# Compressing the sample cache: two neighbouring rows from three products in place of four

## The chip, the cores and the metric

The kernel runs on one core of a Trainium2 chip. The metric is the device time of one execution in microseconds (us). The engines are TensorE (PE in the rows; PEld is its weight load), VectorE (DVE), ScalarE (ACT), GpSimd (POOL) and SyncE (SP), which only issues transfers here. A measurement is the median of several runs.

## The reference, cut to what matters

One step of a two-layer decoder for two groups of requests: a prompt of 512 tokens, and 8 sample requests of 4 new tokens with 2048 cached positions each. In every layer an attention branch reads compressed keys and values. Compressing works on chunks of 16 cache rows: each chunk is multiplied by a weight A (first half of `w1`) and by a weight B (second half), and a hidden row is A of one chunk plus B of the next:

```python
def _compress(rows, pe, w1, b1, w2):
    n = length // CMP_STRIDE                                   # 2048 // 16 = 128 chunks
    ch = rows[:, :n * CMP_STRIDE].reshape(bsz, n, CMP_STRIDE, N_KV, HEAD_DIM)
    ua = jnp.einsum('bnshd,sdf->bnhf', ch + pe[:CMP_STRIDE, None, :], w1[:CMP_STRIDE])
    ub = jnp.einsum('bnshd,sdf->bnhf', ch + pe[CMP_STRIDE:, None, :], w1[CMP_STRIDE:])
    hid = jax.nn.gelu(ua[:, :-1] + ub[:, 1:] + b1)
    return jnp.einsum('bnhf,fd->bnhd', hid, w2)
```

It is done for keys and values, 2 heads, 8 requests and 2 layers, all in float32. The position terms `pe` are folded into the bias. The new tokens of a sample request don't fill a chunk, so only the cached 2048 rows count.

## The kernel before

It is written by hand, engine by engine: each engine runs its own list of instructions in order, and semaphores join them (`sem("compressed")` and the like; `after` gives the count to wait for). Nothing is rearranged by a scheduler.

A layer goes through the input projections (`project`, `project_rows`), the compression, the attention (`prompt_attention`), the output projection and the channel mixer. The compression of a layer has nine units, `compressed_units`: sample requests 0 to 6, the prompt (`cmpp`), and sample request 7. In the text, unit 6 is request 6, and the last unit is request 7.

For a sample unit, GpSimd starts four indirect transfers (L1141) that gather 2 MB of cache rows into one of three slots of the tile `ar` (`av(n)`). It does so in `cache` when the unit three before has been read (`freed`), which is when the `compressed` signal of that unit's second call comes. VectorE turns the slot in 32x32 blocks, in place, one instruction for the keys and one for the values (`turn_chunks`, L1780, signal `chunks_turned`).

TensorE then runs `product(u, v)` (L492), a call for keys (v = 0) and one for values (v = 1). A call has 8 steps `sp` over the rows of a chunk; each step multiplies all 256 columns (2 heads x 128 chunks) by A (L508) and again by B (L509). Both go into the same bank of PSUM, taken from a pair (`"acc"`), at columns that differ by one, so the sum of A of a chunk and B of the next arises there. ScalarE's `compress` (L1362) reads it with the bias through the activation Gelu into `hid`, which holds one unit only, and signals `hidden`. TensorE's `compress2` (L522) is the second layer; `compress` on TensorE calls it for unit x - 1 between the two calls of unit x, and for the last unit at the end. VectorE's `second_layer` (L1965) copies its results out; for the prompt unit it first replicates the hidden rows (`hidrep`, signal `hidden_rep`), for which the second half of `compress2` waits.

Some of the samples' attention runs between the units by `CMP_PARTS`: after unit 4 the scores of requests 0 to 3, after unit 5 their sums over heads ("group"), after unit 6 their values, for which TensorE turns the weights and VectorE copies them (`copy_ts`, L1692).

Where the code stands in the loops sets the order. VectorE's loop was:

```python
for x, u in enumerate(us):
    if x:
        second_layer(us[x - 1])
    if x + 2 < len(us):
        turn_chunks(us[x + 2])
    if x == len(us) - 1:
        second_layer(u)
    if x in CMP_PARTS:
        sample_cmp(*CMP_PARTS[x])
```

Of the kernel before, what the change touches and what calls it, by code (L numbers as in the profile page):

```python
# [23 lines left out]
P = 128  # L24
# [128 lines left out]
def hybrid_step(nc, I, O, known=None):  # L153
    ctx = ExitStack()
    with ctx:
# [27 lines left out]

        WG = P + 24
# [44 lines left out]
        pc_s, pc_p = h4[:, 1024:1280], h4[:, 1280:1536]  # L229
        hidrep = h4[:, 512:768].rearrange("p (h c) -> p h c", h=2)  # L230
# [134 lines left out]
        def _(pe):  # L365
# [124 lines left out]
            def compress(l, us):  # L490

                def product(u, v):  # L492
                    n = load_no[u]
                    hb = take((u, "hid", v), "acc")
                    pe.wait_ge(sem("chunks_turned"), after("chunks_turned", (u, v)))
                    for s4 in range(4):
                        for e in range(2):
                            sp, first = 2 * s4 + e, (s4, e) == (0, 0)
                            if u[1] == "cmp":
                                x = av(n).rearrange("p (c s v h e j) -> p v s e h c j", c=4, s=4, v=2, h=2, e=2)[:, v, s4, e]  # L500
                                o = pst[:, hb, 0:258].rearrange("p (h c) -> p h c", h=2)
                                oa, ob = (o[:, :, k:k + P].rearrange("p h (c j) -> p h c j", j=32) for k in (1, 0))
                                xa, xb = x, x
                            else:
                                x = av(n)[:, 0:1024].rearrange("p (s v h e j) -> p v s e h j", s=4, v=2, h=2, e=2)[:, v, s4, e]
                                oa = ob = pst[:, hb, 0:2 * (NCP - 1)].rearrange("p (h c) -> p h c", h=2)
                                xa, xb = x[:, :, 0:NCP - 1], x[:, :, 1:NCP]
                            nc.tensor.matmul(oa, w1[:, v, sp, :], xa, start=first, stop=False, skip_group_check=True)  # L508
                            i = nc.tensor.matmul(ob, w1[:, v, 8 + sp, :], xb, start=False, stop=sp == 7, skip_group_check=True)  # L509
# [597 lines left out]
        def _(po):  # L1107
# [48 lines left out]
            for l in range(DEPTH):  # L1156
# [7 lines left out]
                po.wait_ge(sem("ov2_zeroed"), now("ov2_zeroed"))  # L1164
                po.wait_ge(sem("projected"), after("projected", (l, "kv", "c1")))
# [141 lines left out]
        def _(ac):  # L1307
# [54 lines left out]
            def compress(u, prev):  # L1362
                nch = NCH if u[1] == "cmp" else NCP
                for v in range(2):
                    ac.wait_ge(sem("compressed"), after("compressed", (u, v)))
                    ac.wait_ge(sem("b1_ready"), after("b1_ready", u[0]))
                    b = psk((u, "hid", v))
                    if prev:
                        ac.wait_ge(sem("compressed2"), after("compressed2", (prev, v)))
# [974 lines left out]
```

## Time and profile before

| | us |
|---|---|
| median of 3 runs (2201.88 to 2205.96) | 2201.99 |
| span of the profiled execution | 2202.8 |
| TensorE busy in it | 2077.3 |
| VectorE / ScalarE / GpSimd busy | 954.2 / 461.2 / 504.8 |
| compression stage of layer 0, from 200 to 329 us | 129 |
| compression stage of layer 1, from 1278 to 1408 us | 130 |

The rows come from one execution that the hardware profiler recorded; its span is its first to its last instruction. In a row of the timeline stand the start, the length, the engine, the line of the code, the instruction, out<-in by tile names, the shapes and the count of records that were merged. A float32 product is recorded as two, with two weight loads. Matmuls overlap, so the distance between two starts tells what one costs, and its length doesn't.

### The profile page before, as it was taken

Reading aid. Unit: us, or ns where it says so; the run is one execution under the profiler, and the core shown is the slowest. Engines: PE = TensorE matmul, PEld = TensorE weight load, DVE = VectorE, ACT = ScalarE, POOL = GpSimd, SP = SyncE. Lnnn points to the kernel's source line nnn. Section 1 sums busy time; section 2 is a strip of 40 time slices with the busy share of each in tenths; the row PEclk is TensorE's granted clock in tenths of the full one; section 3 lists DMA queues with packets and bytes.
Section 4 is the critical chain, followed back from the end, with each engine's and each line's share of the span. In section 5 each row is a group of like instructions: output and inputs, shape, how many; then the busy total and the mean of one; then the engine's idle time right before and its main releaser. Section 6 shows DMA issues by size and latency. Waiting matters only on the chain.

```text
span 2202.8 us, 30665 instructions
## 1 busy us (share of the span) xinstructions
PE 2077.3 (94%) x11930; PEld 1670.3 (76%) x11930; DVE 954.2 (43%) x1945; ACT 461.2 (21%) x1034; POOL 504.8 (23%) x646
## 2 busy tenths in 40 slices
PE   7999996878999999999999999788889999999997
PEld 5789884545888888888887988654578888888885
DVE  3464326564255134144346723465524431532524
ACT  2340013223221011011225111122322211100111
POOL 2001212424213123033300022142331221321322
PEclk9999996879999999999999999877899999999998
DMA  8304432232222222223621053322402322222211
GB/s 274 94 1 164 134 129 96 100 138 57 62 84 77 77 77 79 77 77 95 179 74 33 21 201 124 154 99 94 125 1 77 96 77 77 77 82 72 83 42 46
DMA packets 246639, 205.24 MB, mean 93 GB/s; under 512 B 26808, under 2 KB 232352, under 8 KB 244064
## 3 DMA queue, kind: packets, MB, share of 16 engines
q1 hardware_dynamic: 231680, 126.13, 20.1%
q0 software_dynamic: 14816, 77.15, 9.7%
q8 instruction: 96, 1.57, 0.3%
q14 instruction: 47, 0.39, 0.1%
HBM read 197.09 MB, written 14.48 MB: 96 GB/s over the span
## 4 chain that ended last, share of the span: by engine, by line
PE 86%; DVE 9%; ACT 2%; issue 2%; DMA 0%; POOL 0%; DVEq 0%; SPq 0%; ACTq 0%
PE ps L388 47%; PE ps L880 23%; PE ps L508 5%; PE ps L509 5%; PE ps L569 2%; DVE ar L2067 1%; PE ps L557 1%; DVE ov L1840 1%; DVE ps L2013 1%; ACT ov L1500 1%; DVE wr L2067 0%; DMA ov<-in_x_prompt 0%; DVE ov L1852 0%; PE ps L597 0%; DVE ts L1692 0%
## 5 line engine op out<-in xcount | busy, mean ns | idle before, releaser
L388 PE MATMUL ps<-ov,wr 128*128 128x272 f32 x1024 | 240.7, 392 | 0.0
L880 PE MATMUL ps<-ar,w 128*128 128x272 f32 x960 | 226.5, 392 | 0.0
L388 PEld LDWEIGHTS ps<-ov,wr 128*128 128x128 f32 x1024 | 193.9, 190 | 39.5
L388 PE MATMUL ps<-hT,wr 128*128 128x272 f32 x896 | 212.7, 395 | 0.6 <-ACT ov L1432 0.6
L880 PEld LDWEIGHTS ps<-ar,w 128*128 128x128 f32 x960 | 182.4, 190 | 37.6
L388 PEld LDWEIGHTS ps<-hT,wr 128*128 128x128 f32 x896 | 171.1, 191 | 36.8 <-issue 1.4
L388 PE MATMUL ps<-ov,ar 128*128 128x272 f32 x768 | 180.1, 393 | 2.0 <-DVE hT L2055 2.0
L388 PEld LDWEIGHTS ps<-ov,ar 128*128 128x128 f32 x768 | 145.5, 190 | 32.1 <-issue 2.4
L508 PE MATMUL ps<-ar,w 128*128 128x256 f32 (+1 forms) x576 | 166.1, 370 | 0.0
L509 PE MATMUL ps<-ar,w 128*128 128x256 f32 (+1 forms) x576 | 164.6, 367 | 0.0
L388 PE MATMUL ps<-hT,ar 128*128 128x272 f32 x640 | 151.5, 393 | 0.8 <-ACT ov L1432 0.6
L1600 ACT ACTIVATE ar<-ps 128x272 f32<-128x272 f32 x120 | 47.6, 397 | 475.0 <-PE ps L880 475.0
L388 PEld LDWEIGHTS ps<-hT,ar 128*128 128x128 f32 x640 | 121.3, 190 | 27.1 <-issue 2.4
L1178 POOL TENSOR_SCALAR ov<-ov,sm 128x128 f32<-128x128 f32 (+3 forms) x92 | 94.8, 1044 | 169.1 <-DVE sm L2024 169.1
L1141 POOL DMA_INDIRECT ar<-in_cache_cmp_kv,idi x64 | 61.0, 953 | 264.6 <-PE ps L388 124.7
L509 PEld LDWEIGHTS ps<-ar,w 128*128 128x128 f32 x576 | 107.0, 190 | 13.2
L508 PEld LDWEIGHTS ps<-ar,w 128*128 128x128 f32 x576 | 105.3, 190 | 12.9 <-issue 0.8
L1238 POOL TENSOR_TENSOR ar<-ar 128x272 f32<-128x272 f32 x40 | 35.4, 884 | 347.4 <-ACT ar L1600 347.4
L388 PE MATMUL ps<-ar,w 32*32 32x128 f32 (+1 forms) x896 | 92.0, 522 | 5.3 <-DVE ar L2067 5.3
L1780 DVE STREAM_TRANSPOSE ar<-ar 128x2048 f32<-128x2048 f32 (+1 forms) x36 | 76.8, 2133 | 40.5 <-DMA ar<-in_cache_cmp_kv,idi 39.7
L1708 DVE RECIPROCAL ps<-ps 128x272 f32<-128x272 f32 x16 | 29.9, 1866 | 143.5 <-ACT ps L1338 143.5
L880 PE MATMUL ps<-hT,wr 128*128 128x272 f32 x352 | 87.8, 392 | 0.0
(359 smaller groups left out, 3082.2 us busy)
## 6 DMA issues: line engine op xcount, KB each, us to landing
wr<-in_ffn_w_in SPq DMA_DIRECT2D x53, 512.0 KB, 3.9
ar<-in_ffn_w_in SPq DMA_DIRECT2D x43, 512.0 KB, 3.8
wr<-in_ffn_w_down SPq DMA_DIRECT2D x27, 512.0 KB, 4.1
ar<-in_ffn_w_down SPq DMA_DIRECT2D x21, 512.0 KB, 4.1
ar<-in_cache_win_kv POOLq DMA_DIRECT2D x4, 2048.0 KB, 8.5
out_s_win<-in_cache_win_kv SPq DMA_DIRECT2D x16, 508.0 KB, 8.0
wr<-in_w_in SPq DMA_DIRECT2D x14, 512.0 KB, 3.6
ar<-in_w_in SPq DMA_DIRECT2D x12, 512.0 KB, 3.6
```

The source lines that it names most:

```text
L388: mm = lambda o, a, b, st, sp: nc.tensor.matmul(o, a, b, start=st, stop=sp)
L508: nc.tensor.matmul(oa, w1[:, v, sp, :], xa, start=first, stop=False, skip_group_check=True)
L509: i = nc.tensor.matmul(ob, w1[:, v, 8 + sp, :], xb, start=False, stop=sp == 7, skip_group_check=True)
L557: j = nc.tensor.transpose(pst[:, b, c * P:(c + 1) * P], p_slot(2 * n + h)[:, c * P:(c + 1) * P], ident)
L569: j = nc.tensor.matmul(pst[h * HD:(h + 1) * HD, b, g * P:(g + 1) * P], kvt[br][:, c, P + h * HD:P + (h + 1) * HD], tv(st[n, h])[:, k * P:( ...
L880: j = nc.tensor.matmul(pst[:, b + i, 0:TH], w[:, k, :], rhs(k), start=first and k == 0, stop=k == 3, skip_group_check=True)
L1141: po.indirect_dma_start(av(n)[:, c * 1024:(c + 1) * 1024], None, src, bass.IndirectOffsetOnAxis(ap=ixc, axis=0)).then_inc(sem(name), up(na ...
L1178: nc.gpsimd.tensor_scalar(pv, pv, sm[:, col:col + 1], None, ALU.mult).then_inc(sem("p_weighed"), up("p_weighed", (l, n, h)))
L1238: p(nc.gpsimd.tensor_tensor(r7, r7, r5, ALU.add))
L1600: act(part_of(x, i), pst[:, pair_bank[x] + bi, 0:TH], ACT.Copy).then_inc(sem("part_copied"), up("part_copied", (l, x, f, which)))
L1708: v(V.reciprocal(pst[:, b, 0:TH], pst[:, b, 0:TH]))
L1780: V.transpose(x[:, vv], x[:, vv]).then_inc(sem("chunks_turned"), up("chunks_turned", (u, vv)))
```

## The change

A hidden row 2m is A of chunk 2m plus B of chunk 2m + 1. Row 2m + 1 is A of chunk 2m + 1 plus B of chunk 2m + 2, which equals (A + B) of the sum of these two chunks, less A of chunk 2m + 2 and less B of chunk 2m + 1; and those two products are there already. So a call now has three groups of 8 products with 128 columns: B on the odd chunks into a bank of its own (`"one"`, signal `odd_done`), A on the even chunks, and A + B on the sums of neighbours.

GpSimd forms A + B once a layer into `w1_both`. VectorE forms the sums of neighbours (`pair_chunks`, into `both`, signal `chunks_paired`) and puts the rows together (`combine`: three adds, signal `combined`). ScalarE copies the odd product out of PSUM and applies Gelu to `hid` in place. The prompt unit is computed as before.

```diff
+        w1_both = ts[:, 512:2560].rearrange("p (v s f) -> p v s f", v=2, s=8)
+        h_low = hT[:, 0:4, :].rearrange("p k t -> p (k t)")
+        both = lambda v: h_low[:, v * 1024:(v + 1) * 1024]
...
                     pe.wait_ge(sem("chunks_turned"), after("chunks_turned", (u, v)))
+                    if u[1] == "cmp":
+                        x = av(n).rearrange("p (c s v h e m k) -> p v s e k h c m", c=4, s=4, v=2, h=2, e=2, k=2)[:, v]
+                        xx = both(v).rearrange("p (c s h e m) -> p s e h c m", c=4, s=4, h=2, e=2)
+                        ob = take((u, "odd", v), "one")
...
+                        for s4, e_, sp in steps:
+                            i = nc.tensor.matmul(of_b, w1[:, v, 8 + sp, :], x[:, s4, e_, 1], start=sp == 0, stop=sp == 7, skip_group_check=True)
+                        i.then_inc(sem("odd_done"), up("odd_done", (u, v)))
+                        for s4, e_, sp in steps:
+                            nc.tensor.matmul(of_a, w1[:, v, sp, :], x[:, s4, e_, 0], start=sp == 0, stop=sp == 7, skip_group_check=True)
+                        pe.wait_ge(sem("w1_summed"), after("w1_summed", l))
+                        pe.wait_ge(sem("chunks_paired"), after("chunks_paired", (u, v)))
+                        for s4, e_, sp in steps:
+                            i = nc.tensor.matmul(of_ab, w1_both[:, v, sp, :], xx[:, s4, e_], start=False, stop=sp == 7, skip_group_check=True)
+                        i.then_inc(sem("compressed"), up("compressed", (u, v), frees=[("a", n)]))
+                        return
...
+                po.wait_ge(sem("projected"), after("projected", (l, "kv", "w1")))
+                for vv in range(2):
+                    nc.gpsimd.tensor_tensor(w1_both[:, vv], w1[:, vv, 0:8], w1[:, vv, 8:16], ALU.add).then_inc(sem("w1_summed"), up("w1_summed", l))
                 po.wait_ge(sem("projected"), after("projected", (l, "kv", "c1")))
                 cache(l * A0 + NCMP + NA)
...
                     if u[1] == "cmp":
-                        act(hid_of(u, v), pst[:, b, 0:258].rearrange("p (h c) -> p h c", h=2)[:, :, 1:P],
-                              ACT.Gelu_apprx_tanh, bias=sm[:, 140 + v:141 + v]).then_inc(sem("hidden"), up("hidden", (u, v), frees=[("psum", (u, "hid", v))]))
+                        ac.wait_ge(sem("odd_done"), after("odd_done", (u, v)))
+                        act(of_odd(v), pst[:, psk((u, "odd", v)), 0:P], ACT.Copy).then_inc(sem("odd_copied"), up("odd_copied", (u, v), frees=[("psum", (u, "odd", v))]))
+                        ac.wait_ge(sem("odd_copied"), now("odd_copied"))
+                        ac.wait_ge(sem("combined"), after("combined", (u, v)))
+                        hv = hid_of(u, v)
+                        act(hv, hv, ACT.Gelu_apprx_tanh, bias=sm[:, 140 + v:141 + v]).then_inc(sem("hidden"), up("hidden", (u, v)))
...
+            def pair_chunks(u, vv):
...
+                if x:
+                    ve.wait_ge(sem("compressed"), after("compressed", ((l, "cmp", x - 1), vv)))
+                else:
+                    ve.wait_ge(sem("projected"), after("projected", (l, "kv", "c1")))
+                    v(V.memset(both(vv).rearrange("p (c n m) -> p c n m", c=4, m=16)[:, 3, :, 15], 0.0))
+                a = av(n).rearrange("p (n v q j) -> p v n q j", v=2, q=4, j=32)[:, vv]
+                s = both(vv).rearrange("p (n q m) -> p n q m", q=4, m=16)
+                v(tt(s[:, :, :, 0:15], a[:, :, :, 1:31:2], a[:, :, :, 2:32:2], ALU.add))
+                tt(s[:, 0:12, :, 15], a[:, 0:12, :, 31], a[:, 4:16, :, 0], ALU.add).then_inc(sem("chunks_paired"), up("chunks_paired", (u, vv)))
...
+            def combine(u, vv, prev):
+
+                ve.wait_ge(sem("compressed"), after("compressed", (u, vv)))
+                if prev:
+                    ve.wait_ge(sem("compressed2"), after("compressed2", (prev, vv)))
+                hv = hid_of(u, vv)
+                ve.wait_ge(sem("odd_copied"), after("odd_copied", (u, vv)))
...
+                v(tt(hv[:, :, 0:127:2], of_a, of_b, ALU.add))
+                v(tt(s[:, :, 0:63], of_a[:, :, 1:64], of_b[:, :, 0:63], ALU.add))
+                tt(hv[:, :, 1:127:2], of_ab[:, :, 0:63], s[:, :, 0:63], ALU.subtract).then_inc(sem("combined"), up("combined", (u, vv), frees=[("psum", (u, "hid", vv))]))
...
+                    if x and us[x - 1][1] == "cmp":
+                        combine(us[x - 1], 1, before(x - 1))
+                    if u[1] == "cmp":
+                        pair_chunks(u, 1)
+                        combine(u, 0, before(x))
```

How this moves the instructions, at three places. First TensorE in unit 1 of a layer: the second layer of unit 0, which stands between the two calls, and then the second call; `hid`, `w` and `ar` are the hidden rows, the weights and the turned chunks. Before, with the two lines of the call in turn, eight of each:

```order
L388 MATMUL ps<-hid,w 64x127 x2
L388 MATMUL ps<-w,hid 127x64 x2
L508 MATMUL ps<-ar,w 128x2x128
L509 MATMUL ps<-ar,w 128x2x128
L508 MATMUL ps<-ar,w 128x2x128
```

Now the call is three runs of eight (`hT` holds the sums of neighbours, `ts` the summed weights):

```order
L394 MATMUL ps<-hid,w 64x127 x2
L394 MATMUL ps<-w,hid 127x64 x2
L509 MATMUL ps<-ar,w 128x128 x8
L512 MATMUL ps<-ar,w 128x128 x8
L516 MATMUL ps<-hT,ts 128x128 x8
```

What moved: half as many columns a product, half as many products again, and the third run takes inputs that VectorE and GpSimd must have made. The second place is VectorE from the loop's start to the next transposing; `kcT` and `vc` are what the second layer gives. Before, there were the copies of the second layer and the transposing:

```order
L1992 MEMSET hT 128x136
L1780 STREAM_TRANSPOSE ar<-ar 128x16x128 x2
L1978 COPY kcT<-ps 128x127
L1981 COPY vc<-ps 127x128
L1780 STREAM_TRANSPOSE ar<-ar 128x16x128 x2
```

Now, in a usual unit, from one transposing on, it reads as follows, L1830 to L1832 being `combine` and L1817 and L1818 `pair_chunks`:

```order
L1803 STREAM_TRANSPOSE ar<-ar 128x16x128 x2
L1830 TENSOR_TENSOR hid<-ps,hT 128x2x64
L1831 TENSOR_TENSOR hT<-ps,hT 128x2x63
L1832 TENSOR_TENSOR hid<-ps,hT 128x2x63
L1817 TENSOR_TENSOR hT<-ar 128x64x15
L1818 TENSOR_TENSOR hT<-ar 128x48
L1830 TENSOR_TENSOR hid<-ps,hT 128x2x64
L1831 TENSOR_TENSOR hT<-ps,hT 128x2x63
L1832 TENSOR_TENSOR hid<-ps,hT 128x2x63
L2030 COPY kcT<-ps 128x127
L2033 COPY vc<-ps 127x128
L1817 TENSOR_TENSOR hT<-ar 128x64x15
```

What moved: the `combine` of a unit's second call stands right behind the transposing, and two of each kind lie between two transposings. The third place is VectorE at the end of the stage, where L1969 (now L2021) replicates the prompt unit's hidden rows and the rest copies its second layer out. Before:

```order
L1978 COPY kcT<-ps 128x127
L1981 COPY vc<-ps 127x128
L1969 COPY hT<-hid 128x256
L1984 COPY hT<-ps 128x32
L1988 COPY ov<-ps 32x2x64 x4
L1978 COPY kcT<-ps 128x127
L1981 COPY vc<-ps 127x128
```

Now, from the sums for the last unit's second call on:

```order
L1817 TENSOR_TENSOR hT<-ar 128x64x15
L1818 TENSOR_TENSOR hT<-ar 128x48
L1830 TENSOR_TENSOR hid<-ps,hT 128x2x64
L1831 TENSOR_TENSOR hT<-ps,hT 128x2x63
L1832 TENSOR_TENSOR hid<-ps,hT 128x2x63
L2021 COPY hT<-hid 128x256
L2036 COPY hT<-ps 128x32
L2040 COPY ov<-ps 32x2x64 x4
L1830 TENSOR_TENSOR hid<-ps,hT 128x2x64
L1831 TENSOR_TENSOR hT<-ps,hT 128x2x63
L1832 TENSOR_TENSOR hid<-ps,hT 128x2x63
L2030 COPY kcT<-ps 128x127
```

What moved: the replicating stands behind a `combine` of the last unit, and one more `combine` stands ahead of its second layer.

## Rows read from the trace of the kernel before

**Rows 1.** The page: busy time and share by engine; the chain by engine.

```profile
PE 2077.3 (94%) x11930; PEld 1670.3 (76%) x11930; DVE 954.2 (43%) x1945; ACT 461.2 (21%) x1034; POOL 504.8 (23%) x646
...
PE 86%; DVE 9%; ACT 2%; issue 2%; DMA 0%; POOL 0%; DVEq 0%; SPq 0%; ACTq 0%
```

**Rows 2.** Table by stages: start:end, length, busy time of each engine, granted clock.

```profile
core 0: us, PE busy (x) PEld busy (x) DVE busy (x) ACT busy (x) POOL busy (x), PEclk, DMA share, GB/s
...
200.00:329.00 129.00, 128.16 (x669) 110.24 (x668) 39.55 (x58) 13.79 (x27) 27.08 (x31) 1.00 0.42 144
330.00:450.00 120.00, 91.46 (x1053) 59.71 (x1053) 76.20 (x233) 35.43 (x110) 40.38 (x48) 0.76 0.32 123
```

**Rows 3.** Groups by line and form: records, busy us, mean ns of one.

```profile
L508 PE MATMUL ps<-ar,w 128*128 128x256 f32 x512 | 153.6, 382 | 0.0
```

**Rows 4.** Timeline, TensorE, the stage's first call: start us, us, instruction.

```profile
200.44 0.70 PE L508 MATMUL ps<-ar,w 128*128 128x256 f32 x2
...
200.97 0.59 PE L509 MATMUL ps<-ar,w 128*128 128x256 f32 x2
...
207.02 0.59 PE L509 MATMUL ps<-ar,w 128*128 128x256 f32 x2
```

**Rows 5.** Timeline, TensorE: key/value projection, then the prompt unit of the compression.

```profile
170.52 9.17 PE L388 MATMUL ps<-ar,hT 128*128 128x128 f32 x80
...
179.62 0.60 PE L388 MATMUL ps<-ones,hid 128*128 128x1 f32 x4
...
305.46 0.39 PE L509 MATMUL ps<-ar,w 128*128 128x62 f32 x2
...
308.59 0.39 PE L509 MATMUL ps<-ar,w 128*128 128x62 f32 x2
```

**Rows 6.** Timeline, GpSimd: the first issue of a chunk load, four units.

```profile
200.20 0.95 POOL L1141 DMA_INDIRECT ar<-in_cache_cmp_kv,idi  x1 [62.38 <-PE ps L388]
...
229.61 0.94 POOL L1141 DMA_INDIRECT ar<-in_cache_cmp_kv,idi  x1 [10.13 <-PE ps L509]
...
244.44 0.94 POOL L1141 DMA_INDIRECT ar<-in_cache_cmp_kv,idi  x1 [10.13 <-PE ps L509]
...
289.46 1.00 POOL L1141 DMA_INDIRECT ar<-in_cache_cmp_kv,idi  x1 [13.31 <-PE ps L509]
```

**Rows 7.** Timeline, VectorE: in brackets idle time before and who ended it.

```profile
158.83 0.72 DVE L1872 TENSOR_TENSOR ov<-ov,cst 128x544 f32<-128x544 f32 x1 [2.66 <-PE ps L388]
...
169.21 0.29 DVE L1888 TENSOR_TENSOR ov<-ps,cst 128x128 f32<-128x128 f32 x1
...
200.61 0.18 DVE L1927 TENSOR_TENSOR sm<-ps,cst 128x24 f32<-128x24 f32 x1 [11.71 <-PE ps L388]
...
211.73 4.66 DVE L1780 STREAM_TRANSPOSE ar<-ar 128x2048 f32<-128x2048 f32 x2 [10.03 <-DMA ar<-in_cache_cmp_kv,idi]
...
299.63 4.66 DVE L1780 STREAM_TRANSPOSE ar<-ar 128x2048 f32<-128x2048 f32 x2 [1.97 <-DMA ar<-in_cache_cmp_kv,idi]
...
304.44 0.29 DVE L1692 COPY ts<-ps 127x128 f32<-127x128 f32 x1 [0.16 <-PE ps L644]
```

**Rows 8.** Timeline, TensorE and ScalarE: after unit 6, and the last unit.

```profile
304.84 0.42 PE L388 MATMUL ps<-vc,ts 127*32 127x128 f32 x8 [0.50 <-issue]
...
328.19 0.44 PE L388 MATMUL ps<-hid,w 128*64 128x127 f32 x4
...
328.34 0.47 ACT L1371 ACTIVATE hid<-ps,sm 128x254 f32<-128x254 f32 x1 [7.04 <-PE ps L509]
...
328.96 0.62 PE L388 MATMUL ps<-w,hid 128*127 128x64 f32 x4 [0.34 <-ACT hid L1371]
```

**Rows 9.** Timeline, channel mixer: adds of GpSimd and VectorE, together and alone.

```profile
696.31 1.27 POOL L1231 TENSOR_TENSOR w<-wr 128x512 f32<-128x512 f32 x1 [1.69 <-PE ps L880]
...
696.65 1.23 DVE L2248 TENSOR_TENSOR ov<-ov 128x272 f32<-128x272 f32 x1
...
722.32 0.44 DVE L2248 TENSOR_TENSOR ov<-ov 128x272 f32<-128x272 f32 x1
```

More of the change, by code:

```diff
@@ L498, in product @@
                             sp, first = 2 * s4 + e, (s4, e) == (0, 0)
[L499 to L509, printed above, removed]
+                            x = av(n)[:, 0:1024].rearrange("p (s v h e j) -> p v s e h j", s=4, v=2, h=2, e=2)[:, v, s4, e]
+                            o = pst[:, hb, 0:2 * (NCP - 1)].rearrange("p (h c) -> p h c", h=2)
+                            nc.tensor.matmul(o, w1[:, v, sp, :], x[:, :, 0:NCP - 1], start=first, stop=False, skip_group_check=True)
+                            i = nc.tensor.matmul(o, w1[:, v, 8 + sp, :], x[:, :, 1:NCP], start=False, stop=sp == 7, skip_group_check=True)
                     i.then_inc(sem("compressed"), up("compressed", (u, v), frees=[("a", n)]))
@@ L1164, in _ @@
                 po.wait_ge(sem("ov2_zeroed"), now("ov2_zeroed"))
+                po.wait_ge(sem("w1_loaded"), after("w1_loaded", l))
+                po.wait_ge(sem("projected"), after("projected", (l, "kv", "w1")))
+                for vv in range(2):
+                    nc.gpsimd.tensor_tensor(w1_both[:, vv], w1[:, vv, 0:8], w1[:, vv, 8:16], ALU.add).then_inc(sem("w1_summed"), up("w1_summed", l))
                 po.wait_ge(sem("projected"), after("projected", (l, "kv", "c1")))
@@ L1992, in _ @@
                 v(V.memset(pp[:, :], 0.0))
+                before = lambda x: us[x - 1] if x else (l - 1, "cmp", DB - 1) if l else None
+                pair_chunks(us[0], 0)
                 for x, u in enumerate(us):
+                    if x and us[x - 1][1] == "cmp":
[3 more added lines that the diff above has]
+                        combine(u, 0, before(x))
                     if x:
                         second_layer(us[x - 1])
+                    if x + 1 < len(us) and us[x + 1][1] == "cmp":
+                        pair_chunks(us[x + 1], 0)
                     if x + 2 < len(us):
@@ L1998, in _ @@
                     if x == len(us) - 1:
+                        combine(u, 1, before(x))
                         second_layer(u)
```

17 lines of the change are left out of this document (13 added, 4 removed).

## The prediction

> **What bounds the kernel now.** I read the page's engine shares and its chain first: TensorE is busy 94% of a span of 2202.8 us, and 86% of the chain that ended last is TensorE's [rows 1]. So work taken from TensorE's path counts in full, as long as nothing else becomes late. The next view is the table by stages. The compression is the stretch from 200 to 329 us (layer 0) and from 1278 to 1408 us (layer 1). In layer 0's, TensorE is busy 128.2 of 129 us at a granted clock of 1.00, the 2.4 GHz level; VectorE works 39.6 us of it, ScalarE 13.8, GpSimd 27.1 [rows 2]. TensorE is the bound there and the others have room. In the attention stage behind it TensorE works 91 of 120 us at a mean clock of 0.76, a mixture of the two levels; the change does not touch it, and its start only moves.
>
> **TensorE's work.** The trace has 512 records of each of the two products' 256-column form [rows 3]; a float32 product leaves two records (x2 in [rows 4]), so there are 512 products in all, 16 in each of 32 calls of `product` on sample units (2 layers, 8 units, keys and values). From one call's second product to its sixteenth, 14 steps take 207.02 - 200.97 = 6.05 us, 0.432 us each [rows 4], and a call takes 16 x 0.432 = 6.91 us. The rhythm of the loads confirms it: the fourth unit's follows the third's after 244.44 - 229.61 = 14.83 us [rows 6], two calls and 1.0 us of second-layer products.
>
> Afterwards a call has 24 products of 128 columns. Such products, with the same 128x128 weights, stand in the key/value projection: 40 of them take 179.62 - 170.52 = 9.10 us, 0.2275 us each [rows 5]. 24 x 0.2275 = 5.46 us. So the columns fall by 25% (4096 to 3072) and the time by 21%: half the columns cost more than half the time. How near the floor this is, the prompt unit's products of 62 columns show: 14 steps in 308.59 - 305.46 = 3.13 us, 0.224 us each [rows 5]. Under 128 columns the weights set the pace, not the columns. The saving is 1.45 us a call, 32 x 1.45 = **46.4 us**. With 0.224 it would be 49, the better end. The Trainium skill's page "TensorE: Matmul & The Clock Gate", section "LDWEIGHTS (loading the stationary operand)", has a weight load take its columns divided by 1.2 per ns whatever is streamed behind it; at 107 ns a load and two loads a product a call would be an estimated 5.1 us and the saving 57 us. The 62-column rows come to 112 ns a load, close to it; I keep the rows' 0.2275 for 128 columns.
>
> 16 of the 24 products read every second element of a chunk's row (B the odd, A the even chunks); no row of the trace has a moving operand with such a step. Bounds: it costs nothing (0.2275), or each column costs as much as two packed ones (0.432). I take the first, since what sets the pace in these products is the weights; the other end is a rival below. The Trainium skill's page "Advanced Engine Details and Errata", section "SBUF Cachelines", asks for at least two hits in each 16-byte line for full speed, which a step of 8 bytes just gives; by it the sum stays as it is, and no row here shows it.
>
> Each call now also waits in its middle for `chunks_paired` and `w1_summed`. If they are long set, the price lies between nothing and the 0.1 us by which a call's first product after another group is late (first start to second start is 0.53 against 0.43 us [rows 4]); I take 0.03 us, 32 x 0.03 = 1 us.
>
> **What is added elsewhere, and its cover.** GpSimd adds the two weight halves, 2 instructions of 1024 columns a layer. An add of 512 columns takes it 1.27 us [rows 9], so by width 2.5 us each, 5.1 us. It waits for the "w1" projection and then sits idle until 200.20, 62 us after its last work [rows 6]: cost nothing. While it adds, VectorE is in its query rotations with two SBUF operands, and an add of 272 columns with two such operands takes VectorE 0.44 us alone, but 1.23 us where one of GpSimd's was running, until 0.3 us after that one's end [rows 9]. VectorE may so be late by up to 5.1 us; it is idle 11.7 us before 200.61 [rows 7], and that covers it. Without the cover it would be 10 us for both layers.
>
> VectorE per sample unit: today two transposes (4.66 us) and two copies (0.3 each). From its rows (544 columns 0.72, 128 columns 0.29, so about 0.15 us + 1.04 ns a column [rows 7]) each `pair_chunks` is 960 and 48 columns, 1.15 + 0.21 and gaps, 1.44 us; each `combine` three adds of 128 columns, 0.99 us. Together 4.66 + 0.66 + 2 x 1.44 + 2 x 0.99 = 10.2 us, against a unit of 2 x 5.46 + 1.03 = 11.95 us on TensorE. It fits, but by 1.8 us, so the dates matter. ScalarE adds one copy of 128 columns a call (about 0.3 us) and is never late for it.
>
> **Which dates are missed.** Between the last product of a call and the activation there is now VectorE's `combine`, and VectorE takes things in order, behind a transposing that waits for a chunk load. A load is started when a unit ends and its transposes are done 14.8 us later (289.46 to 299.63 + 4.66 = 304.29 [rows 6, 7]), whatever TensorE does.
> - Usual unit: `combine` of the second call ends at 14.8 + 1.1, the activation (0.47 us [rows 8] and signals) at 16.5 us after the unit's start; TensorE asks for it after the next unit's first call, at 11.95 + 5.46 + 0.4 = 17.8. No wait, 1.3 us to spare.
> - First unit: the transposes end at 211.73 + 4.66 = 216.39 [rows 7], the activation at 218.05; TensorE asks at 200.44 + 3 x 5.46 + 0.4 = 217.2. Wait 0.9 us.
> - Unit 6: after it TensorE transposes the group's weights and waits for VectorE's copy, which stands behind the transposing of the last unit. Today that copy starts at 304.44, 0.16 us after TensorE's work [rows 7], so the two ends meet; from the load's start at 289.46 to TensorE's next products at 304.84 [rows 6, 8] nothing shrinks. Unit 6's gain is lost: 2.7 us.
> - Prompt unit: its `hidden_rep` copy now stands behind `combine` of the last unit, which waits for the first half of that second layer. TensorE then waits for one `combine` (0.99), one copy (0.29) and signals: 1.5 us.
> - Last unit: TensorE today waits for the activation from the first half's 328.19 to 328.96 [rows 8]; one `combine` more is 1.2 us.
>
> That is 6.3 us a layer, 12.6 us in all. **Sum: -46.4 + 1.0 + 12.6 = -32.8 us.** The attention's loads are started by the ends of units 6, 7 and 8 and so come as early as before in relation to their users. The profiled span of 2202.8 lies 0.8 us above the median run of 2201.99; I subtract from the median: **2169 us**.
>
> **Rivals.** (1) No waits: the combining is quicker or the last units' dates shift, and the gain is 45 us, 2157. Against it: the copy of unit 6 stands behind a transposing whose end hangs on a load alone. 10%. (2) VectorE or the loads become the rhythm. `pair_chunks` reads with a step on two SBUF operands, just while GpSimd starts chunk loads, and the stretched add [rows 9] shows that the two engines can hinder each other. The Trainium skill's page "SBUF — State Buffer", section "SBUF: two separate sides", calls this an exclusive lock between a VectorE instruction with two SBUF inputs and a GpSimd one that reads SBUF. If a load lands 2 us later or the adds take twice as long, the 1.3 us to spare are used up and 0.7 us lost in each of 7 units a layer, 10 us in all: 2179. For it: the slack is small; against: the loads' own time (10 us to the transposing) has been the same throughout [rows 6, 7]. 14%, and 3% that it goes so far that nothing is gained. (3) The slower end: the stepped reads run at half rate. 16 x 0.432 + 8 x 0.2275 = 8.73 us a call, 1.82 above today's, 58 us in 32 calls, and 5.4 us of the waits stay: 2266. It decides from 0.32 us a stepped product on, 1.4 times the packed one; there the call is as long as today's. For it: no row shows a stepped moving operand. 9%.
>
> **How the numbers follow.** My forecast has 64%. The range is 2156 to 2183: the no-wait case, forecast and the late-load case with some margin, which leaves out the half-rate reads and the case without gain. A measurement of this kernel tells about 0.2% (4 us) from no change. Faster 0.88 (64 + 10 + 14), same 0.03, slower 0.09.
>
> **What would show it.** Right: product starts 0.23 us apart on all three groups of a call; unit starts 12 us apart from the second unit on; VectorE's 64x15 adds near 1.15 us; a wait of TensorE near 2.7 us behind unit 6, near 1.5 us at the prompt unit's second layer, about 2 us at the last; a compression stage of 112 us instead of 129. Wrong: stepped products 0.3 us or more apart (3); second-layer products that wait for the activation in every unit (2); a granted clock under 1.00 in the stage, which nothing in my sum allows for; or an attention stage that grows by what the compression gave.

## The result, and the profile after

The changed kernel takes 2190.7 us (median of 4 runs, 2183.57 to 2193.14) against 2203.05 us for the kernel before on the same chip (4 runs, 2201.88 to 2205.96). The ratio is 0.9936, 95% interval 0.9918 to 0.9955: faster by about 12 us, where 34 had been forecast from 2203. The sign was right, the time lies 7.7 us above the top of the range. The profiled execution has a span of 2187.0 us, 15.8 less than before.

From the page: busy time of each engine, and the chain that ended last by engine (answering to [rows 1]).

```profile
PE 2049.4 (94%) x12442; PEld 1668.5 (76%) x12442; DVE 1033.0 (47%) x2109; ACT 471.2 (22%) x1066; POOL 518.2 (24%) x650
...
PE 78%; DVE 10%; issue 6%; ACT 2%; POOL 2%; DMA 1%; SPq 1%; DVEq 0%; ACTq 0%; POOLq 0%
```

TensorE's share of the chain fell from 86% to 78%, and the time in which the chain waited for nothing that the profile shows ("issue") rose from 2% to 6%. TensorE's busy time fell by 27.9 us only, though 32 calls should have become some 46 us shorter. So something made other records longer. The first call of the stage says that it was not the new products themselves: TensorE's timeline (start us, us, instruction; 16 records are 8 products), answering to [rows 4].

```profile
204.88 1.95 PE L509 MATMUL ps<-ar,w 128*128 128x128 f32 x16
206.67 1.95 PE L512 MATMUL ps<-ar,w 128*128 128x128 f32 x16
208.46 1.95 PE L516 MATMUL ps<-hT,ts 128*128 128x128 f32 x16
210.24 1.95 PE L509 MATMUL ps<-ar,w 128*128 128x128 f32 x16
```

The two groups that read every second element (L509, L512) and the packed one (L516) start 1.79 us apart, 0.223 us a product, and nothing is lost at the two waits in the middle of a call. A call takes 210.24 - 204.88 = 5.36 us.

Now the end of the stage in layer 0, TensorE again, from the transpose behind unit 6 on (L524 and L525 are the prompt unit, L509 from 299.44 on the last unit).

```profile
282.84 0.27 PE L660 MATMUL ps<-cst,hT 128*127 128x128 f32 x1
285.60 0.43 PE L394 MATMUL ps<-vc,ts 127*32 127x128 f32 x8 [2.49 <-issue]
285.96 0.43 PE L524 MATMUL ps<-ar,w 128*128 128x62 f32 x2
286.23 0.39 PE L525 MATMUL ps<-ar,w 128*128 128x62 f32 x2
...
289.24 0.64 PE L524 MATMUL ps<-ar,w 128*128 128x62 f32 x2
289.66 0.63 PE L525 MATMUL ps<-ar,w 128*128 128x62 f32 x2
...
299.44 3.11 PE L509 MATMUL ps<-ar,w 128*128 128x128 f32 x16
302.38 1.95 PE L512 MATMUL ps<-ar,w 128*128 128x128 f32 x16
...
307.98 0.63 PE L394 MATMUL ps<-w,hT 128*128 128x64 f32 x4 [1.63 <-DVE hT L2021]
308.45 3.63 PE L509 MATMUL ps<-ar,w 128*128 128x128 f32 x16
311.88 1.99 PE L512 MATMUL ps<-ar,w 128*128 128x128 f32 x16
...
317.43 0.63 PE L394 MATMUL ps<-w,hid 128*127 128x64 f32 x4 [1.41 <-ACT hid L1392]
```

The waits are where the prediction put them. But the prompt unit's products, which nobody changed, start 0.22 us apart at first and from 288 us on 0.43 us apart. From 285.96 to the last unit's start at 299.44 it is 13.48 us. Before, the same work took 8.15 us, between these two rows of the kernel before (there L508 computes both the prompt unit and, from 313.34 on, the last unit):

```profile
305.19 0.43 PE L508 MATMUL ps<-ar,w 128*128 128x62 f32 x2
...
313.34 0.65 PE L508 MATMUL ps<-ar,w 128*128 128x256 f32 x2
```

In layer 1 it is 15.38 us (1353.47 to 1368.85) in place of 8.15. The table by stretches shows the clock (start:end, length, busy time of each engine, granted clock; answering to [rows 2]): whole stage and prompt unit, layer 0, then layer 1.

```profile
core 0: us, PE busy (x) PEld busy (x) DVE busy (x) ACT busy (x) POOL busy (x), PEclk, DMA share, GB/s
199.40:318.00 118.60, 111.90 (x926) 108.22 (x925) 76.20 (x140) 18.41 (x42) 29.29 (x32) 0.93 0.46 158
286.00:299.40 13.40, 13.40 (x75) 12.96 (x73) 4.62 (x10) 1.02 (x3) 0.00 (x0) 0.58 0.35 141
1266.60:1386.90 120.30, 113.50 (x925) 109.62 (x924) 76.19 (x140) 18.45 (x42) 30.68 (x32) 0.91 0.46 155
1353.50:1368.80 15.30, 15.30 (x75) 14.86 (x73) 4.62 (x10) 1.02 (x3) 0.00 (x0) 0.50 0.30 123
```

In the kernel before, the stage ran at 1.00 throughout, in both layers. Now it is 0.93 and 0.91, and over the prompt unit 0.58 and 0.50: TensorE works at the lower of its two levels, 1.2 GHz, behind the 2.49 us (2.30 in layer 1) in which it stood still.

For all that follows, the stage is measured from the first product of its first call to the first score product behind the last unit, and the attention from there to the first row of the output projection.

| us | stage, layer 0 | stage, layer 1 | attention, layer 0 | attention, layer 1 |
|---|---|---|---|---|
| before | 129.1 | 129.1 | 214.2 | 210.9 |
| after | 118.6 | 120.3 | 213.6 | 216.0 |

The stages gave 10.5 and 8.8 us, the stage began 1.0 us earlier, the attentions 0.6 less and 5.1 more: 15.8 together. All else is equal to within 0.1 us.

### The profile page after: what moved, and what is told of

It reads as the page before. It is cut to its first block, busy times and chain, and to the rows that moved or that the text cites. A ratio compares the mean times of both kernels' runs of the same rounds, so it can differ in the third digit from the quotient of the medians.

```text
span 2187.0 us, 32018 instructions
## 1 busy us (share of the span) xinstructions
PE 2049.4 (94%) x12442; PEld 1668.5 (76%) x12442; DVE 1033.0 (47%) x2109; ACT 471.2 (22%) x1066; POOL 518.2 (24%) x650
## 4 chain that ended last, share of the span: by engine, by line
PE 78%; DVE 10%; issue 6%; ACT 2%; POOL 2%; DMA 1%; SPq 1%; DVEq 0%; ACTq 0%; POOLq 0%
PE ps L394 47%; PE ps L896 23%; POOL ar L1157 2%; PE ps L585 2%; DVE ar L2129 1%; PE ps L573 1%; DVE ov L1892 1%; DVE ps L2075 1%; PE ps L509 1%; ACT ov L1523 1%; PE ps L512 1%; PE ps L516 1%; PE ps L524 1%; PE ps L525 1%; DMA ar<-in_cache_cmp_kv,idi 1%
## 5 line engine op out<-in xcount | busy, mean ns | idle before, releaser
L896 PEld LDWEIGHTS ps<-ar,w 128*128 128x128 f32 x960 | 182.5, 190 | 37.5
L394 PEld LDWEIGHTS ps<-hT,wr 128*128 128x128 f32 x896 | 170.1, 190 | 36.2 <-issue 1.4
L1803 DVE STREAM_TRANSPOSE ar<-ar 128x2048 f32<-128x2048 f32 (+1 forms) x36 | 76.8, 2134 | 16.9 <-DMA ar<-in_cache_cmp_kv,idi 16.0
L1523 ACT ACTIVATE ov<-ps,sm 128x128 f32<-128x128 f32 (+3 forms) x92 | 45.8, 512 | 179.7 <-DVE sm L2075 171.4
L2075 DVE CUSTOM_DVE_ANT_0 ps<-ps,w 128x128 f32<-128x128 f32 (+3 forms) x128 | 60.0, 519 | 46.4 <-PE ps L394 28.7
L896 PE MATMUL ps<-hT,w 128*128 128x272 f32 x320 | 79.9, 393 | 0.0
L896 PEld LDWEIGHTS ps<-hT,wr 128*128 128x128 f32 x352 | 66.9, 190 | 13.7
```

Of the source, the lines that this page charges most:

```text
L394: mm = lambda o, a, b, st, sp: nc.tensor.matmul(o, a, b, start=st, stop=sp)
L896: j = nc.tensor.matmul(pst[:, b + i, 0:TH], w[:, k, :], rhs(k), start=first and k == 0, stop=k == 3, skip_group_check=True)
L1523: act(p_slot(m)[:, x * L:(x + 1) * L], pst[:, b + h, x * L:(x + 1) * L], ACT.Exp, scale=-1.0, bias=sm[:, mc:mc + 1], accum_out=sm[:, col:c ...
L1803: V.transpose(x[:, vv], x[:, vv]).then_inc(sem("chunks_turned"), up("chunks_turned", (u, vv)))
L2075: V.tensor_tensor_reduce(out=sv, in0=sv, in1=mask_row(i), scale=-1.0, scalar=3.0e38, op0=ALU.add, op1=ALU.min, accum_out=sm[:, mc:mc + 1]) ...
```

## Experiments

**Theory:** the two new standstills of TensorE (about 2.5 us behind unit 6, 1.6 us in the last unit) make its clock fall, and the work behind them runs at half pace; that is the missing gain. **Rival 1:** the short products themselves, whose weights set the pace, lower the clock. **Rival 2:** the loss is in the attention (its 5.1 us), and the stage is chance.

### The late turn: take away what makes TensorE wait

VectorE's timeline of the changed kernel shows why TensorE stood still: the copy that it waits for (L1715) is behind the transposing of the last unit's chunks (L1803), which itself had waited for its load.

```profile
280.52 4.66 DVE L1803 STREAM_TRANSPOSE ar<-ar 128x2048 f32<-128x2048 f32 x2 [1.70 <-DMA ar<-in_cache_cmp_kv,idi]
285.21 0.29 DVE L1715 COPY ts<-ps 127x128 f32<-127x128 f32 x1
```

The last unit's products come 14 us later (299.44 against 285.21), so the transposing can go behind.

```diff
                     if x and us[x - 1][1] == "cmp":
                         combine(us[x - 1], 1, before(x - 1))
+                    if x == len(us) - 2:
+                        turn_chunks(us[x + 1])
...
-                    if x + 2 < len(us):
+                    if x + 3 < len(us):
                         turn_chunks(us[x + 2])
```

> The changed kernel with one edit: VectorE turns the last sample unit's chunks (two transposes, 4.66 us) after it has copied the transposed weights that TensorE waits for behind unit 6, not before. In the trace of the changed kernel TensorE stands still there for 2.49 us (layer 0) and 2.30 us (layer 1), and the products behind run at half pace until the last unit has begun (first calls 0.43 us a product in place of 0.22). Theory (the standstill drops the granted clock): the wait falls to about 0.6 us, the prompt unit takes 8 us again in place of 13.5 and 15.4, and the first group of the last unit 2.0 us in place of 3.1 and 3.7; that is 1.9 + 5.4 + 1.2 = 8.5 us in layer 0 and 1.7 + 7.2 + 1.7 = 10.6 in layer 1, so 19 us less than the changed kernel, about 2172 us, ratio to the kernel before 0.986. Rival 1 (the clock falls because of the short weight-bound products themselves, not the standstill): only the waits go, 3.6 us, about 2187, and the prompt unit stays at half pace. Rival 2 (the time is lost in the attention, and the stage is only where the trace happened to show it): no change, 2190.

Measured: 2168.46 us (2166.2 to 2170.21), ratio 0.985 (0.9829 to 0.9871). TensorE's timeline, layer 0:

```profile
280.38 0.27 PE L660 MATMUL ps<-cst,hT 128*127 128x128 f32 x1
281.15 0.42 PE L394 MATMUL ps<-vc,ts 127*32 127x128 f32 x8 [0.50 <-issue]
...
289.66 2.01 PE L509 MATMUL ps<-ar,w 128*128 128x128 f32 x16
...
297.11 0.63 PE L394 MATMUL ps<-w,hT 128*128 128x64 f32 x4 [1.63 <-DVE hT L2021]
297.58 2.00 PE L509 MATMUL ps<-ar,w 128*128 128x128 f32 x16
```

The wait is 0.50 us as in the kernel before, the prompt unit takes 8.15 us (281.51 to 289.66) again, and both of the last unit's first groups run at full pace, the second of them although 1.63 us of waiting stand before it. The stages are 108.0 and 108.6 us. Two moved instructions a layer give 22 us (18 against the second run of the changed kernel, below), of which only 3.8 are the waits. Rival 1 falls: the same products, with the same columns, keep the clock.

### A standstill in the kernel before

If a standstill does it, it must do it to the old four products as well. VectorE does two operations that nobody needs ahead of the copy behind unit 6.

```diff
                     else:
+                        if G == 0:
+                            ve.wait_ge(sem("turned"), after("turned", (l, G, "cs")))
+                            low = hT[:, 0:4, :].rearrange("p k t -> p (k t)")
+                            for c in (960, 640):
+                                v(tt(low[:, 0:c], low[:, 1024:1024 + c], low[:, 1024:1024 + c], ALU.max))
                         copy_ts((l, G, "cs"), P, 127)
```

> The kernel before, with four products and 256 columns, and a standstill put in: VectorE does two operations of 960 and 640 columns that nobody needs (about 2.0 us) ahead of the copy that TensorE waits for behind unit 6, in both layers, so that the wait there grows from 0.50 to about 2.5 us, as long as in the changed kernel. Theory (a standstill of 2.5 us inside the dense stage drops the granted clock): the prompt unit's 8.15 us become 13 to 15 and part of the last unit runs at half pace, so that 4 us of added wait cost 4 + 10 to 18 = 14 to 22 us: about 2217 to 2225 us, ratio 1.006 to 1.010. Rival 1 (it takes the short products of the new form): only the added waits show, 2207 us, ratio 1.002, clock 1.00 throughout the stage.

Measured: 2229.56 us (2224.39 to 2230.53), ratio 1.012 (1.01 to 1.014): 26.6 us slower for 4.1 us of added waiting. The prompt unit, layer 0, and the granted clock over it in both layers:

```profile
304.50 0.43 PE L388 MATMUL ps<-vc,ts 127*32 127x128 f32 x8 [2.55 <-DVE hT L1963]
...
318.25 1.17 PE L508 MATMUL ps<-ar,w 128*128 128x256 f32 x2
```

```profile
304.50:318.20 13.70, 13.70 (x80) 13.06 (x81) 0.94 (x3) 0.52 (x2) 0.00 (x0) 0.59 0.37 144
1391.70:1407.00 15.30, 15.30 (x80) 14.66 (x81) 0.94 (x3) 0.52 (x2) 0.00 (x0) 0.53 0.34 130
```

The same 0.5 to 0.6 as in the changed kernel, with not one of its products. The prompt unit takes 13.4 and 15.0 us in place of 8.15. The stages grow by 8.5 and 10.2 us (137.6 and 139.2), which is within the 14 to 22 us expected. The median is 4.6 us above what was expected. The traced run (2224.8) is within it, and in its trace layer 1's attention took 214.5 us against 210.9; where the slower runs lost the rest was not traced.

### The same wait, but filled

The sharpest test keeps the changed kernel's order and its wait, and only keeps TensorE busy in it.

```diff
                     b = take((l, G, "Ocs"), "quad")
+                    if G == 0:
+                        for f in range(10):
+                            nc.tensor.matmul(pst[:, b, 0:P], w1[:, 0, f % 8, :], w1[:, 1, f % 8, :], start=True, stop=True)
                     pe.wait_ge(sem("copied_v"), after("copied_v", (l, G, "cs")))
```

> The changed kernel with the wait behind unit 6 kept at its length, but TensorE busy in it: ten products of 128 columns that nobody needs (10 x 0.223 = 2.2 us), into the bank that the weighted values then overwrite, stand between the transpose and the wait. Theory (the clock falls because TensorE stands still): the prompt unit takes 8 us at full pace with no wait removed, 5.4 + 1.2 us less in layer 0 and 7.2 + 1.7 in layer 1, so 15 us less than the changed kernel, about 2175 us, ratio 0.988. Rival 1 (the prompt unit's and the new form's short products lower the clock whatever comes before): half pace as in the changed kernel, 2190. Rival 2 (loss elsewhere): 2190.

Measured: 2172.56 us (2170.64 to 2174.66), ratio 0.9868 (0.9849 to 0.9886).

```profile
282.18 0.27 PE L660 MATMUL ps<-cst,hT 128*127 128x128 f32 x1
282.29 2.40 PE L665 MATMUL ps<-w 128*128 128x128 f32 x20
285.25 0.43 PE L394 MATMUL ps<-vc,ts 127*32 127x128 f32 x8 [0.57 <-DVE ts L1718]
```

```profile
285.30:293.70 8.40, 8.40 (x80) 7.96 (x80) 4.49 (x10) 1.03 (x3) 0.00 (x0) 1.00 0.58 226
1344.30:1352.70 8.40, 8.40 (x80) 7.96 (x81) 4.61 (x10) 1.02 (x3) 0.00 (x0) 1.00 0.62 241
```

The weighted values start just as late behind the transpose (3.07 us here, 2.76 in the changed kernel), but the clock is 1.00 and the prompt unit takes 8.1 us. More work on TensorE makes the kernel 18 us faster (14 against the second run of the changed kernel, below). It is 4.1 us slower than the late turn, which had also removed 3.8 us of waits. This is the cleanest proof: neither the order nor the length of the wait nor the kernel's own products changed, only whether TensorE stood still. It is also the kernel that the prediction had priced, with its waits at their own length: stages of 111.5 and 109.7 us, where 112 was forecast.

### The wait in the last unit

`hidden_rep`, for which TensorE waits 1.63 us, needs nothing from the last unit; VectorE makes it before that unit's `combine` instead of after it. Together with the late turn, and alone:

```diff
                     if u[1] == "cmp":
                         pair_chunks(u, 1)
+                        if x and us[x - 1][1] == "cmpp":
+                            replicate(us[x - 1])
                         combine(u, 0, before(x))
```

(`replicate` is the `hidden_rep` copy, taken out of `second_layer`.)

> As the run with the late turn, and VectorE also replicates the prompt unit's hidden values before it combines the last unit's first half, not after, so that TensorE does not wait 1.63 us in the middle of the last unit. Theory (a standstill drops the clock behind it): beyond the 19 us of the late turn the 1.63 us wait goes in both layers and, in layer 0, the 1.6 us that the group behind it lost at half pace; 3.3 + 1.6 = 5 us more, about 2167 us, ratio 0.984. Rival 1 (the products themselves lower the clock): the two waits go, 2 x (1.9 + 1.6) = 7 us, about 2184, and half pace stays. Rival 2: no change, 2190.

Measured: 2161.52 us (2158.3 to 2162.99), ratio 0.9815 (0.9796 to 0.9833), 29 us under the changed kernel. The stages are 106.3 and 107.1 us. The 1.63 us waits are gone; the attention came out at 212.8 and 212.5 us. The gain over the late turn, 7 us, is more than the two waits of 3.3. In the trace of the late turn the attention's first group of products ran partly at half pace in both layers (32 records in 3.44 and 2.98 us, in place of 1.93 here), behind two waits of 1.63 and 1.41 us close together. In the next run's trace, with only the 1.41 us left, the group took 3.49 us in layer 0 and 1.94 in layer 1, so the clock can fall behind these shorter waits too, and does not always.

> The changed kernel with the early replicate alone; the 2.5 us standstill behind unit 6 stays. Theory: the two 1.63 us waits go, and what the last group lost at half pace behind them in some of the layers (1.6 us): 3.3 to 6.5 us under the changed kernel, 2182 to 2186 us; the prompt unit runs at half pace as before. If the early replicate alone were what the combined run gained, 2168.

Measured: 2181.93 us (2172.47 to 2186.29), ratio 0.991 (0.9895 to 0.9925), the lower end of what the theory said. But the traced run is the fastest of the four, and there the prompt unit ran at half pace in one layer only. The row of the wait and the first group behind the prompt unit, in both layers:

```profile
286.18 0.43 PE L394 MATMUL ps<-vc,ts 127*32 127x128 f32 x8 [2.05 <-issue]
...
294.68 2.01 PE L509 MATMUL ps<-ar,w 128*128 128x128 f32 x16
...
1340.12 0.66 PE L394 MATMUL ps<-vc,ts 127*32 127x128 f32 x8 [1.98 <-issue]
...
1356.09 3.73 PE L509 MATMUL ps<-ar,w 128*128 128x128 f32 x16
```

The wait is about 2.0 us here; in layer 0 the clock stayed (8.1 us), in layer 1 it fell (15.4 us). In the same trace TensorE also waited 1.94 us in the first unit of layer 0, and the clock stayed. So at about 2 us it goes one way or the other; what decides it is not shown.

### A shorter standstill in the kernel before

Only the 960-column operation of the earlier edit, so that the wait grows to the length of the one in the last unit.

> The kernel before with a shorter standstill put in behind unit 6 in both layers: one unneeded operation of VectorE of 960 columns (1.2 us) ahead of the copy that TensorE waits for, so that the wait grows from 0.50 to about 1.7 us, the length of the wait at the prompt unit's second layer in the changed kernel (1.63), behind which the products ran at half pace once in two layers. If 1.7 us is enough to drop the clock, it costs 2.4 us of waits and 6 to 9 us of half pace in each layer: about 2218 us. If it is not, only the waits show: 2205 us. With half pace in one layer of two, about 2212.

Measured: 2210.78 us, but with a spread that no other kernel here has: 10 runs from 2203.89 to 2226.68, mean granted clock 0.954 to 0.943. Ratio 1.0049 (1.0021 to 1.0076). The traced run (2205.5) shows waits of 1.69 us in both layers, the prompt unit at full pace and stages of 130.3 us: just the added wait. The slowest runs are as slow as those with the long standstill. That in these the clock fell is likely from their clock and was not seen in a trace.

### The attention's 5 us

> The changed kernel as it is, looked at a second time. In its first trace the stretch from the end of the second compression stage to the first row of that layer's output projection took 215.98 us, 5.1 more than in the kernel before (210.87), with the same rows in it and a granted clock that falls and rises at other moments. If that is the change's doing, the second trace shows 215 to 217 us there again; if it is chance, anything from 211 to 217. The stage itself: half pace in the prompt unit again in both layers if it follows from the 2.5 us standstill; in one or none if it was chance. Time about 2190 us.

Measured: 2186.6 us (2179.95 to 2190.1), ratio 0.9914 (0.9892 to 0.9936). The attention of layer 1 took 212.7 us this time, that of layer 0 214.1; in the trace of the kernel before with the short standstill, layer 1's took 212.8. So most of the 5.1 us came and went without the change, and Rival 2 falls. The half pace was there again: behind standstills of 2.40 and 2.73 us the prompt unit took 15.4 us in both layers. (The stretches below also take in the weighted values ahead of it, and in layer 1 the start of the last unit.)

```profile
286.40:302.30 15.90, 15.90 (x80) 15.08 (x81) 4.61 (x10) 1.02 (x3) 0.00 (x0) 0.50 0.33 127
1357.60:1373.70 16.10, 16.10 (x82) 15.46 (x82) 4.61 (x10) 1.10 (x4) 0.00 (x0) 0.51 0.31 121
```

### Further on: the head of the attention

If standstills are that dear, those of the attention should be too; its mean clock is 0.76 [rows 2]. Unneeded products were put into three more waits of each layer.

> The kernel with the late turn and the early replicate, and unneeded products of 128 columns in three more waits of TensorE in each layer, in banks that are overwritten afterwards: 6 (1.34 us) in the 1.41 us before the last second layer, 26 (5.8 us) in the 6.33 us, 16 (3.6 us) in the 4.26 us that stand at the head of the attention. In the trace without them TensorE runs at half pace from the 6.33 us wait on, for some 38 us of which it is busy about 25. Theory (the clock falls because TensorE stands still): the attention's first 20 us run at full pace until the next unfilled wait of 5.12 us; 10 to 15 us of work at half pace becomes 5 to 8, of which what is on the path is gained, 5 to 14 us over both layers, about 2150 us. Rival 1 (the attention's narrow products, 32 rows or 32 columns, lower the clock by themselves): half pace there as before, 2161. Rival 2 (the attention's head is bound by other engines, not TensorE): full pace but the same time, 2161.

Measured: 2171.44 us (2170.19 to 2173.4), ratio 0.9854 (0.9837 to 0.9872), 10 us slower than without them. The 26 products did not fill the wait, and the row shows why.

```profile
317.65 8.60 PE L659 MATMUL ps<-cst 128*128 128x128 f32 x52 [6.32 <-ACT ov L1532]
```

The fill of 26 products had to wait for its own PSUM bank, until the very moment that it should have bridged. It lay behind the 6.32 us and added 8.60 us (7.42 in layer 1). That the kernel lost 10 and not 16 us hints that something came back. Next, the fills go into a bank that is free by then (bank 6); the one ahead of the last second layer is left out, and a third one stands ahead of the sample weights' transposes:

```diff
+            def keep_busy(n):
+                for s, n_ in freed(("psum", S.last_use[6])):
+                    pe.wait_ge(s, n_)
+                for f in range(n):
+                    nc.tensor.matmul(pst[:, 6, 0:P], ident, ident, start=True, stop=True)
...
                 elif part == "group":
+                    if G:
+                        keep_busy(26)
                     b = take((l, G, "gsum"), "quad")
```

> As the fills further on, with the fault of that run mended: there the 26 unneeded products stood behind the wait for their own bank (8.60 and 7.42 us of them began only where the 6.32 us wait ended). Here they go into a bank that the attention has not begun to use, so that they lie inside the waits: 26 (5.8 us) in the 6.33 us, 16 (3.6 us) in the 4.26 us, and 30 (6.7 us) in the wait ahead of the first transposes of the sample weights, 5.12 us at half pace and 8.09 in the run with the misplaced fills. Theory (TensorE's standstills lower the clock): full pace through the head of the attention; the misplaced fills cost 17 us and that run lost only 10, so 7 us were given back by the pace, and the 16 us that follow at half pace (340 to 356 us) add up to 8 a layer where TensorE is on the path: 2138 to 2154 us. Rival (the head is bound by VectorE and ScalarE, and a faster TensorE only waits longer): 2158 to 2162 us.

Measured: 2151.5 us (2146.33 to 2155.76), ratio 0.9766 (0.9751 to 0.9781), the fastest here, 39 us under the changed kernel. Its timeline and its stretches in layer 0, and then the same stretches with the late turn and the early replicate only:

```profile
308.89 6.07 PE L542 MATMUL ps<-cst 128*128 128x128 f32 x52
315.29 0.49 PE L394 MATMUL ps<-hT,cst 128*128 128x127 f32 x2 [0.32 <-ACT ov L1535]
...
336.55 0.66 PE L719 MATMUL ps<-cst,kcT 128*128 128x128 f32 x4 [1.37 <-DVE ts L1727]
...
337.24 3.63 PE L394 MATMUL ps<-ar,w 32*32 32x512 f32 x32
```

```profile
300.00:320.00 20.00, 17.01 (x242) 14.79 (x241) 12.55 (x54) 6.17 (x22) 2.55 (x4) 1.00 0.54 211
320.00:340.00 20.00, 17.83 (x232) 14.81 (x235) 15.52 (x43) 6.70 (x28) 9.76 (x16) 1.00 0.00 1
```

```profile
300.00:320.00 20.00, 11.89 (x182) 9.70 (x182) 11.39 (x45) 6.17 (x22) 2.55 (x4) 0.79 0.53 211
320.00:340.00 20.00, 10.63 (x127) 8.49 (x124) 15.57 (x49) 6.70 (x28) 7.89 (x13) 0.50 0.00 1
```

In layer 0 the clock stays at 1.00 through the head of the attention, so the narrow products there do not lower it by themselves. The attentions take 205.2 and 209.4 us in place of 212.8 and 212.5. In layer 0, from the group sum to the sample weights' transposes it is 21.3 us here (315.29 to 336.55) and 23.3 there (316.02 to 339.29), though TensorE's own rows are about 0.6 as long: that part hangs on VectorE and ScalarE, as the rival said. The larger part of the gain, with which the time comes out as the theory had it, lies behind it: from those transposes to the output projection it is 172.9 us in place of 178.4. Layer 1 gained less (3.1 us in place of 7.6). There the clock was 1.00 only up to the same transposes; behind a wait of 1.38 us, as long as the one of layer 0 (1.37), it fell (0.62 from 1383.9 to 1390.6 us), and the next group took 6.16 us in place of 3.63.

```profile
1383.84 0.66 PE L719 MATMUL ps<-cst,kcT 128*128 128x128 f32 x4 [1.38 <-DVE ts L1727]
...
1384.54 6.16 PE L394 MATMUL ps<-ar,w 32*32 32x512 f32 x32
```

## Why the prediction was right or wrong

- **The products** (46.4 us). Right, and slightly better: 6.91 - 5.36 = 1.55 us a call, 49.6 us in 32 calls, the better end that the text gave. A 128-column product costs 0.223 us, the same as one of 62 columns. The Trainium skill's page "TensorE: Matmul & The Clock Gate", section "LDWEIGHTS (loading the stationary operand)", from which 57 us had been estimated, gives an estimated 107 ns a load. That is about 5% too fast for these rows, with 111.7 ns a record.
- **Stepped reads** (rival 3, 9%). They cost nothing: L509 and L512 keep the same pace as the packed L516. The Trainium skill's page "Advanced Engine Details and Errata", section "SBUF Cachelines", asks for two hits in each 16-byte line. A step of 8 bytes gives them, and the rows agree: 1.79 us for the stepped group and for the packed one.
- **The waits in the middle of a call** (1.0 us). They cost nothing that a row shows.
- **GpSimd's sums.** Two adds of 2.57 us, against 2.5 predicted, at 156.77 us; VectorE's 544-column adds beside them took 1.88 and 2.01 us instead of 0.72, about 2.4 us late, and the cover held.
- **VectorE's load and the usual unit.** The adds of 960 columns take 1.16 us, units follow each other every 11.73 us (predicted 11.95), no usual unit waits for its activation. Right; rival 2 did not come.
- **The waits at the dates** (12.6 us). Right in place, and right in sum by some luck, since two misses partly cancel: one wait was left out and the one behind unit 6 was set 0.7 to 0.9 us a layer too high. First unit 0.59 and 1.15 us (predicted 0.9), the group's sum 0.58 and 0.30 (not predicted), unit 6 2.49 and 2.30, of which 0.50 is in the kernel before, so 2.0 and 1.8 were added (predicted 2.7), prompt 1.63 (1.5), last unit 1.41 less the 0.34 of before (1.2). Together 11.8 us.
- **The step that failed** is the sum's tacit one: a wait was priced at its own length. -49.6 + 11.8 = -37.8 us is what products and waits make; the stages gave 19.3. The missing 18.5 us are TensorE's clock: by that sum a stage takes 110.2 us, against 118.6 and 120.3 measured, and with the wait filled it took 111.5 and 109.7. In layer 0 the prompt unit lost 13.48 - 8.15 = 5.3 us at half pace, the first groups of the last unit's two calls 1.1 and 1.6; in layer 1 the prompt unit lost 7.2, the last unit's first call 2.2. That is 17.4 of the 18.5 us. The standstill behind unit 6 so cost 6.4 us in layer 0 and 9.4 in layer 1 beyond its length. The text named "a granted clock under 1.00 in the stage" as what would make it wrong, and gave it no chance and no price, though [rows 2] stood before it: an attention with waits at 0.76, a compression without any at 1.00.
- **The rest.** Layer 1's attention took 216.0 us in one trace of the changed kernel and 212.7 in the other, so a single trace's total says less than its stage.

The Trainium skill's page "TensorE: Matmul & The Clock Gate", section "HAM oscillation — how this bites in real kernels", tells of a kernel whose matmuls restart at the lower clock after each wait for data. The runs agree for a single wait inside an otherwise dense stage; but the waits that did it here, 1.98 to 2.73 us, are shorter than those of that kernel.

## What to carry to other kernels

On a TensorE-bound stage, price a new wait at its length and then at what runs behind it at half clock: here 2.3 to 2.7 us of standstill cost some 6 to 9 us more. A change that shortens TensorE's work uncovers what used to be hidden behind it; look for the instruction that is queued, on another engine, ahead of the one that TensorE needs, and move it. Where a wait cannot be moved, unneeded products inside it can be worth more than they cost, if they do not themselves wait for a bank.

## What the runs showed of the hardware

- TensorE's granted clock, full until then, behind a single standstill in a dense stage: it fell at 1.98, 2.30, 2.40, 2.49, 2.55 (twice) and 2.73 us, and stayed at 2.05, 1.94 and 1.69 (twice). Where it fell, it remained at 1.2 GHz for some 13 to 21 us of work in which TensorE was never idle for longer than a few tenths of a microsecond.
- Waits of 1.63 us a few microseconds after the clock had come back made it fall again in layer 0 of both traces of the changed kernel (first group behind it 3.63 us, and 2.74 in the second run, instead of 2.00), and not in layer 1 of either. With the late turn and with the filled wait, where the clock had been full, the same wait did not make it fall at once (2.00 or 2.01 us in all four layers).
- Shorter waits can do it as well. Behind the 1.41 us at the end of the stage the attention's first group ran wholly or partly at half pace (2.98 to 3.62 us in place of 1.93) in five of eight traced layers where the 1.63 us wait stood some 8 us ahead of it, and in one of six where it did not. In the attention, 1.38 us did it once and 1.37 us did not.
- A float32 product with 128x128 weights costs 0.223 us at full clock for 128 columns and for 62, packed or with a step of two elements (8 bytes).
- The spread of the kernel before was widest with the standstill of middle length: 2196.38 to 2208.1 us over 13 runs without it, 2203.89 to 2226.68 over 10 with 1.69 us, 2224.39 to 2230.53 over 5 with 2.55 us. That the clock falls in some of the runs with 1.69 us and not in others would explain it, and was not seen in a trace.
